# Streaming-encoder layer: the second block's tokens transposed by TensorE, weight deadlines as a chain, the first block's last tile in halves

**Profile.** The page is one execution under the profiler, slowest core; times in us unless marked ns, Lnnn a source line. Parts: engine busy times, 40 slices in busy tenths (PEclk is TensorE's granted clock), DMA queues, the critical chain, the costliest instruction groups (busy, mean ns, idle before and its releaser), DMA issues.

```text
span 1299.9 us, 27403 instructions; the slowest of 8 cores (1298.3 to 1299.9 us)
## 1 busy us (share of the span) xinstructions
PE 1267.5 (98%) x8316; PEld 597.5 (46%) x8316; DVE 967.2 (74%) x1772; ACT 743.3 (57%) x1091; POOL 513.2 (39%) x769
## 2 busy tenths in 40 slices
PE   6989999999999999999999999999999999999996
PEld 3434444444444444444444444444444444444443
DVE  2479976878777696776877777787777868868487
ACT  5765565665545565565654556565564565656562
POOL 2455442533334352443533434443344333424233
PEclk9989999999999999999999999999999999999998
DMA  9994323312233322223213223223223213232022
GB/s 289 321 241 123 88 72 86 90 42 74 74 83 91 90 63 53 83 75 87 82 37 87 78 78 90 60 72 67 82 81 90 68 48 85 74 86 58 10 74 74
DMA packets 126000, 117.15 MB, mean 90 GB/s; under 512 B 103200, under 2 KB 103200, under 8 KB 125728
## 3 DMA queue, kind: packets, MB, share of 16 engines
q1 hardware_dynamic: 125856, 115.40, 31.8%
HBM read 57.69 MB, written 33.55 MB: 70 GB/s over the span
## 4 chain that ended last, share of the span: by engine, by line
PE 94%; DMA 3%; POOL 1%; SPq 1%; ACT 1%; issue 1%; DVE 0%; POOLq 0%; DVEq 0%; ACTq 0%
PE mm L673 33%; PE sc L673 16%; PE mm L684 13%; PE mm L787 12%; PE sc L989 6%; PE sc L1045 5%; PE sc L684 4%; PE sc L787 4%; DMA xs<-w_in 3%; PE mm L856 0%; SPq L587 0%; POOL xs L956 0%; PE sc L856 0%; DMA xnT<-xhb 0%; ACT PT L1002 0%
## 5 line engine op out<-in xcount | busy, mean ns | idle before, releaser
L673 PE MATMUL mm<-xnT,w_in_sb 128*128 128x512 bf16 x2072 | 505.0, 380 | 5.7 <-POOL w_in_sb L511 4.0
L1002 ACT ACTIVATE PT<-sc 128x1024 bf16<-128x1024 f32 (+1 forms) x288 | 270.0, 1002 | 124.1 <-PE sc L989 123.1
L673 PEld LDWEIGHTS mm<-xnT,w_in_sb 128*128 128x128 bf16 x2072 | 195.6, 98 | 204.3 <-issue 19.3
L673 PE MATMUL sc<-xnT,w_in_sb 128*128 128x512 bf16 x1000 | 247.1, 379 | 0.0
L1045 PE MATMUL sc<-vA,PT 128*128 128x65 bf16 x2240 | 203.2, 193 | 1.9 <-DVE PT L1029 1.8
L1045 PEld LDWEIGHTS sc<-vA,PT 128*128 128x128 bf16 x2240 | 149.3, 97 | 109.3 <-issue 3.5
L1063 POOL TENSOR_TENSOR pvs<-pvs,rden 128x256 f32<-128x256 f32 x128 | 125.4, 980 | 161.3 <-DVE rden L1062 85.7
L1029 DVE TENSOR_TENSOR PT<-PT,etab 128x512 bf16<-128x512 bf16 (+1 forms) x304 | 119.8, 404 | 87.4 <-ACT PT L1002 83.3
L684 PE MATMUL mm<-w_in_sb,xnT 128*128 128x512 bf16 x768 | 183.9, 379 | 0.0
L787 PE MATMUL mm<-w_out_sb,yT 128*128 128x512 bf16 x720 | 174.2, 379 | 0.0
L673 PEld LDWEIGHTS sc<-xnT,w_in_sb 128*128 128x128 bf16 x1000 | 93.9, 98 | 102.5 <-issue 7.9
(11 more groups left out here) (120 smaller groups left out, 1487.3 us busy)
## 6 DMA issues: line engine op xcount, KB each, us to landing
xs<-x SPq DMA_DIRECT2D x64, 512.0 KB, 4.7
out<-xs SPq DMA_DIRECT2D x60, 512.0 KB, 3.1
xs<-w_in SPq DMA_DIRECT2D x20, 512.0 KB, 12.7
g1bc_sb<-w_in SPq DMA_DIRECT2D x4, 512.0 KB, 12.7
b1bc_sb<-w_in SPq DMA_DIRECT2D x4, 512.0 KB, 14.4
vA<-w_in SPq DMA_DIRECT2D x4, 512.0 KB, 14.0
yT<-ytok SPq DMA_TRANSPOSE x128, 2.3
out<-xs SPq DMA_DIRECT2D x8, 256.0 KB, 2.1
```

What stands on the lines that cost most here:

```text
L673: P.op("pe", lambda e, i=i, kc=kc: e.matmul(mm[i][:, :], lhsT=w_in_sb[:, kc, c0:c0 + 128], rhs=xnT[:, sl, kc, :], start=(kc == 0), stop=(k ...
L1002: P.op("act", lambda e, x=x, sp=sp, w=w: e.activation(out=PT[:, sp, :, 0:w], in_=sc[x][:, :, 0:w], func=AF.Exp, scale=0.125), reads=scr[x] ...
```

**Timings so far.**

| | before |
|---|---|
| time, median of 3 runs | 1301.56 us (1301.37 to 1301.79) |
| the profiled execution's own time | 1301.55 us |
| its span (slowest core) | 1299.9 us |
| spans of the 8 cores | 1298.3 to 1299.9 us |
| TensorE matmul busy | 1267.5 us (98%) |
| VectorE / ScalarE / GpSimd busy | 967.2 (74%) / 743.3 (57%) / 513.2 us (39%) |
| granted TensorE clock, mean of the core | 0.994 |

**Task.**

```python
def layer_norm(x, g, b): ...            # mean, variance over 1024, eps 1e-5, fp32
def chunk_attention(q, k, v, rel_bias): ...
    # 8 heads of 64; each chunk of 64 frames sees itself and 8 chunks before it;
    # bias by clipped relative distance, softmax
def short_gated_conv(bg, cg, h, conv_w, conv_b): ...   # bg * causal_conv3(cg * h), per channel
def mixer_layer(x, w_in, rel_bias, conv_w, conv_b, w_out):
    proj = jnp.einsum('bsd,de->bse', x, w_in)           # 1024 -> 8 x 512
    q, k, v, z_a, bg, cg, h, z_c = jnp.split(proj, 8, axis=-1)
    y_att = chunk_attention(heads(q), heads(k), heads(v), rel_bias) * jax.nn.silu(z_a)
    y_conv = short_gated_conv(bg, cg, h, conv_w, conv_b) * jax.nn.silu(z_c)
    return jnp.einsum('bse,ed->bsd', jnp.concatenate([y_att, y_conv], axis=-1), w_out)
def reference(x, ln0_g, ln0_b, w_in, rel_bias, conv_w, conv_b, w_out, ln_g, ln_b):
    x = layer_norm(x, ln0_g, ln0_b)                     # x: (32, 2048, 1024) fp32
    return layer_norm(2 ** 0.25 * x + mixer_layer(...), ln_g[0], ln_b[0])
```

**Patch.** The four tiles of block 1 are no longer turned by transposing DMAs. TensorE does it, in four units of 8 transposes into PSUM (`unit_T`), placed among the last convolution units of block 0; the affine of the entry LayerNorm is applied while ScalarE or VectorE copies PSUM to `xnT`, and the eight in-place VectorE passes fall away. Tiles 2 and 3 of block 1 get buffers of their own in the unused half of `gate`, and the normalising pass may go to VectorE as well. In the scheduler, weight and token loads of the start get deadlines as a serial chain: each has to be done a transfer's time before the next one's. The last tile of block 0 is loaded, normalised and turned in two halves, and the small constants are loaded after the tokens. The exponentiated bias table is tracked by head instead of as a whole. The scheduler's assumed queue time of a transposing DMA goes from 1.2/0.31 = 3.9 to 7.6 us per MB, which acts on the order in all blocks.

```diff
@@ -33,6 +33,8 @@
 DYN = True
 SPARE = 0.6
 FRAC = 0.5
+FRAC0 = 0.5
+CHAIN = True
 BEFORE = 14
 AFTER = 9
 LU = 2
@@ -50,6 +52,7 @@
 
 DMA_MB = 0.31
 PASSES = 3
+TR_MB = 7.6
 RISK = {"dma": 3.0, "sp": 1.5, "op": 0.3, "share": 0.2, "free": 8.0}
 EARLY = 10.0
 BACKLOG = 4.0
@@ -127,11 +130,15 @@
                 n["alap"] = 1e9
             n["at"] = t
         succ = [[] for _ in nodes]
+        link = 1e9
         for k in range(len(nodes) - 1, -1, -1):
             n = nodes[k]
             if not succ[k]:
                 n["alap"] = min(n["alap"], n["at"] + 60.0, t + 8.0)
             n["alap"] -= n.get("early", 0.0)
+            if n.get("chain"):
+                n["alap"] = min(n["alap"], link)
+                link = n["alap"] - n["mb"] / DMA_MB
             for d in n["deps"]:
                 succ[d].append(k)
                 nd = nodes[d]
...
-                dmaq = max(dmaq, s + 0.15) - n["mb"] * 1.2 / DMA_MB
+                dmaq = max(dmaq, s + 0.15) - n["mb"] * TR_MB
...
@@ -456,12 +463,20 @@
         n = b * TPB + t
         s = slot_of(b, t)
         P.dma("sp", lambda e: e.dma_start(out=xs[:, s, :], in_=x_d[n]), "xl%d" % s, writes=["xs%d" % s])
+        if b == 0:
+            P.nodes[-1]["chain"] = CHAIN
 
 
     load_tile(0, 0)
+    for t in range(1, TPB - 1):
+        load_tile(0, t)
+    for k in range(2):
+        P.dma("sp", lambda e, k=k: e.dma_start(
+            out=xs[:, TPB - 1, k * 512:(k + 1) * 512], in_=x_d[TPB - 1][:, k * 512:(k + 1) * 512]),
+            "xh%d" % k, writes=["xs%dh%d" % (TPB - 1, k)], mb=0.25)
+        P.nodes[-1]["chain"] = CHAIN
     P.dma("sp", lambda e: e.dma_start(out=cst[:], in_=cst_d), "cst", writes=["cst"], mb=0.02)
-    for t in range(1, TPB):
-        load_tile(0, t)
+    P.nodes[-1]["chain"] = CHAIN
 
...
@@ -486,8 +501,10 @@
             P.op("act", lambda e, h=h: e.activation(
                 out=etab[:, h, :], in_=rtab_sb[:, h * 256:(h + 1) * 256], func=AF.Exp,
                 bias=nrc[:, h:h + 1], scale=1.0),
-                reads=xn1 + ["nrc"], writes=["etab"], us=t_act(256, 1))
-        P.op("pool", lambda e: e.memset(etab[64:128, :, 0:64], 0.0), writes=["etab"], us=0.5)
+                reads=xn1 + ["nrc"], writes=["etab%d" % h], us=t_act(256, 1))
+            if h % 2:
+                P.op("pool", lambda e, h=h: e.memset(etab[64:128, h - 1:h + 1, 0:64], 0.0),
+                     writes=["etab%d" % (h - 1), "etab%d" % h], us=0.2)
 
     def scale_consts():
...
@@ -507,9 +524,12 @@
         buf, br = bufs[nbuf[0] % len(bufs)]
         nbuf[0] += 1
         P.dma("sp", lambda e: e.dma_start(out=buf, in_=src), "ws_" + br[0], writes=br)
+        P.nodes[-1]["chain"] = CHAIN
         v = buf.rearrange("p (a c) -> p a c", c=128) if len(dst.shape) == 3 else buf
-        P.any_op({"pool": (lambda e: e.tensor_copy(out=dst, in_=v), 1.25),
-                  "act": (lambda e: e.activation(out=dst, in_=v, func=AF.Copy), 1.05)}, reads=br, writes=[res])
+        copy = lambda e: e.tensor_copy(out=dst, in_=v)
+        P.any_op({"pool": (copy, 1.25), "dve": (copy, 1.2)} if nbuf[0] < 3 else {
+            "pool": (copy, 1.25), "act": (lambda e: e.activation(out=dst, in_=v, func=AF.Copy), 1.05)},
+            reads=br, writes=[res])
 
     def load_tab(dst, src, res, scaled=False):
         P.dma("sp", lambda e: e.dma_start(out=dst[:], in_=src), "tab_" + res, writes=[res])
@@ -528,6 +548,7 @@
                 if nblk > 1:
                     for t in range(TPB):
                         load_tile(1, t)
+                        P.nodes[-1]["chain"] = CHAIN
                 load_tab(ag0, g0bc_d, "ag0", True)
                 load_tab(ab0, b0bc_d, "ab0", True)
             cast_w(bufs, w_in_d[u], w_in_sb[:, :, u * 128:(u + 1) * 128], "w_in%d" % u)
...
     def xh(b, t):
-        if b == 0 and t >= 2:
+        if b <= 1 and t >= 2:
             return gate[:, 1, 2 * (t - 2):2 * (t - 2) + 2, :].rearrange("p a c -> p (a c)"), "gate1_%d" % t
         return xhb[:, t % 2, :], "xhb%d" % (t % 2)
...
         P.op("dve", lambda e: e.bn_stats(out=stats0[:, u, k, :], in_=xs[:, s, k * 512:(k + 1) * 512]),
-             reads=["xs%d" % s], writes=["stats0_%d" % u], us=0.7)
+             reads=["xs%dh%d" % (s, k) if b == 0 and t == TPB - 1 else "xs%d" % s],
+             writes=["stats0_%d" % u], us=0.7)
 
     def ln0_aggr(b, t):
         u = par(b, t)
...
         u = par(b, t)
         v, vr = xh(b, t)
-        P.op("act", lambda e: e.activation(out=v, in_=xs[:, s, :], func=AF.Identity,
-                                           bias=nmr0[:, t:t + 1], scale=rstd0[:, u:u + 1]),
-             reads=["xs%d" % s, "nmr0_%d" % t, "rstd0_%d" % u], writes=[vr], us=t_act(D, 2))
+        if b == 0 and t == TPB - 1:
+            half = ["xs%d" % s, "xs%dh0" % s, "xs%dh1" % s]
+            P.op("dve", lambda e: e.tensor_scalar(
+                out=v[:, 0:512], in0=xs[:, s, 0:512], scalar1=mv0[:, u, 0:1], scalar2=rstd0[:, u:u + 1],
+                op0=ALU.subtract, op1=ALU.mult),
+                reads=half + ["mv0_%d" % u, "rstd0_%d" % u], writes=[vr + "a"], us=0.6)
+            P.op("act", lambda e: e.activation(out=v[:, 512:D], in_=xs[:, s, 512:D], func=AF.Identity,
+                                               bias=nmr0[:, t:t + 1], scale=rstd0[:, u:u + 1]),
+                 reads=half + ["nmr0_%d" % t, "rstd0_%d" % u], writes=[vr + "b"], us=t_act(512, 2))
+            return
+        both = {"act": (lambda e: e.activation(out=v, in_=xs[:, s, :], func=AF.Identity,
+                                               bias=nmr0[:, t:t + 1], scale=rstd0[:, u:u + 1]), t_act(D, 2)),
+                "dve": (lambda e: e.tensor_scalar(out=v, in0=xs[:, s, :], scalar1=rstd0[:, u:u + 1],
+                                                  scalar2=nmr0[:, t:t + 1], op0=ALU.mult, op1=ALU.add), 1.2)}
+        P.any_op(both if b else {"act": both["act"]},
+                 reads=["xs%d" % s, "nmr0_%d" % t, "rstd0_%d" % u], writes=[vr])
 
     def second_T(t):
 
         ln0_xhat(1, t)
         acts.add((1, t))
-        v, vr = xh(1, t)
-        P.dma("sp", lambda e: e.dma_start_transpose(out=xnT[:, 1, :, t * 128:(t + 1) * 128], in_=v),
-              "tx%d" % t, reads=[vr], writes=["xnT1_%d" % t], mb=0.25, tr=True)
-
-    def second_affine(kc):
-        P.op("dve", lambda e: e.tensor_scalar(
-            out=xnT[:, 1, kc, :], in0=xnT[:, 1, kc, :], scalar1=g0T[:, kc:kc + 1], scalar2=b0T[:, kc:kc + 1],
-            op0=ALU.mult, op1=ALU.add),
-            reads=["cst"] + ["xnT1_%d" % t for t in range(TPB)], writes=["xnT1k%d" % kc], us=0.4)
-        P.nodes[-1]["early"] = 6.0 - 0.4 * kc
+
+    def unit_T(kp):
+        i = next_mm()
+        for kc in (2 * kp, 2 * kp + 1):
+            for t in range(TPB):
+                v, vr = xh(1, t)
+                P.op("pe", lambda e, i=i, kc=kc, t=t, v=v: e.transpose(
+                    mmb[i][:, kc % 2 * 512 + t * 128:kc % 2 * 512 + t * 128 + 128],
+                    v[:, kc * 128:(kc + 1) * 128], ident[:]),
+                    reads=[vr, "ident"], writes=["mm%d" % i], us=0.065)
+                yield
+        for kc in (2 * kp, 2 * kp + 1):
+            src = mmb[i][:, kc % 2 * 512:kc % 2 * 512 + 512]
+            P.any_op({"act": (lambda e, src=src, kc=kc: e.activation(
+                          out=xnT[:, 1, kc, :], in_=src, func=AF.Identity,
+                          bias=b0T[:, kc:kc + 1], scale=g0T[:, kc:kc + 1]), 0.77),
+                      "dve": (lambda e, src=src, kc=kc: e.tensor_scalar(
+                          out=xnT[:, 1, kc, :], in0=src, scalar1=g0T[:, kc:kc + 1], scalar2=b0T[:, kc:kc + 1],
+                          op0=ALU.mult, op1=ALU.add), 0.54)},
+                     reads=["cst"] + (["xnT1k0"] if kc else []),
+                     writes=["xnT1k%d" % kc, "mm%d" % i] + ([] if kc else xn1))
 
     def ln0_act(b, t):
         s = slot_of(b, t)
...
                     v[:, kc * 128:(kc + 1) * 128], ident[:]),
-                    reads=[vr, "ident"], writes=[tb[kc][1]], us=0.1)
+                    reads=[vr + ("" if t < TPB - 1 else "a" if kc < 4 else "b"), "ident"],
+                    writes=[tb[kc][1]], us=0.1)
             warm({1: 12, 2: 8}.get(t, 0))
         for kc in range(8):
             src = tb[kc][0]
@@ -658,7 +706,9 @@
     def xr(b, kc, t=None):
         if b == 0:
             return ["xnTk%d" % kc]
-        return (["xnT1k%d" % kc] if b == 1 else []) + ["xnT%d_%d" % (b % 2, tt) for tt in (range(TPB) if t is None else [t])]
+        if b == 1:
+            return ["xnT1k%d" % kc] + xn1
+        return ["xnT%d_%d" % (b % 2, tt) for tt in (range(TPB) if t is None else [t])]
 
     def wcol(c):
         if c < 8:
...
@@ -1186,7 +1240,9 @@
         elif b:
             units += conv[0] + conv[1] + conv[2] + qk[0] + qk[1] + conv[3] + qk[2] + za + qk[3]
         else:
-            units += conv[0] + conv[1] + conv[2] + conv[3] + qk[0] + qk[1] + qk[2] + za + qk[3]
+            tr = [unit_T(kp) for kp in range(4)]
```

(17 more changed lines are left out.)

**Predicted.** TensorE, busy 98% of the span, was taken to set the end, with only its first-block stops winnable. Terms: -6.7 + 1.7 + 0.7 - 0.6 + 1.0 = -3.9, so 1297.7 us, 8 in 10 within 1294.5 to 1301.5.

**Outcome.** The edit hardly moved the run time (+0.42%).

The changed kernel is slower: 1307.5 and 1307.9 us beside 1301.4 to 1301.8 us before, a ratio of 1.0042 with a 95% interval of 1.0026 to 1.0058, or 5.5 us. (Executions in which one die ran at a lower clock are left out of all ratios here.)

A forecast was written before the change was run, and what follows sets the result against it.

The forecast's parts named there:

- the stop gone: -6.7: End of the first block: TensorE's stop for the last weight, wait plus lowered clock, was to vanish, winning 6.7 us.
- The 3.99 us: End of the first block: TensorE, done at 76.29, waits 3.99 us for the cast of the last weight; counted as won.
- The clock: Over 80 to 88 us the granted clock's mean is 0.66, about 2.7 us of lost matmul time; counted as won.
- The 1.7 us for 32 transposes: Added TensorE work for the second block's tokens: 32 transposes of 128 columns at about 0.054 us each, +1.7 us.
- The 0.7 us for the last evictions: First projection of the second block waits for the last two evictions, one after the other on one bank: +0.7 us.
- The 0.6 us from halving the last tile: At the start, halving the last tile shortens the 1.24 us ScalarE pass to about half: -0.6 us.
- The chain: Weight loads' deadlines become a chain, nothing stands before them; with this the last weight was expected some 5 us earlier.
- "+1.0 given back": Over 100 to 104 us, a TensorE some 5 us earlier meets the same residual passes on busy VectorE: +1.0 us.
- The way to the other side: Evictions queue behind crowded VectorE and ScalarE, transposes stop TensorE about as long as the weight did, clock falls: 1303 us.

**Why the prediction was wrong.**

Forecast was 1297.7 us, 3.9 us faster; measured is 5.5 us slower. The main cause has two halves. The gain did not come: with the transposes moved to TensorE alone, the kernel took as long as before (ratio 1.0000, 0.9990 to 1.0011), since they cost TensorE 1.9 us of work and won back no more than 2.3 us of waits and halved clock in the first block (mean of the cores). And the loss comes with the other parts, through the order of work: each gives the list scheduler other deadlines, and TensorE then waits in new places. With the last tile of the first block in halves on top of the transposes the kernel took 1306.3 us, which is 3.9 of the 5.5 us, although the halves add no work for TensorE. In the full change the first block ends 3.3 us later on the mean of the cores, 2.3 us by more matmul work and 1.2 by more waiting, less 0.3 of halved clock; 2.7 us more are lost in the later blocks, which the diff doesn't touch. That an order alone can cost as much as was lost in the later blocks is shown by the kernel before with one assumed DMA figure of the scheduler changed and the same work: it took 1304.9 us (ratio 1.0017, 1.0007 to 1.0028), with 3.6 us lost behind the first block.

- **The step that failed: "the stop gone: -6.7".** The prediction took the wait of 3.99 us for the last weight, and the halved clock behind it, as time that comes back once the transposing DMAs no longer hold the SP queue. The queue did become free: the last weight was issued at 66.6 us instead of 71.1 (median of the cores). But its cast ended at 78.9 us instead of 78.4, since GpSimd, in its fixed order, now did the second block's normalisation first. And an earlier weight did not end the block earlier. With the transposes alone its cast ended at 76.1 us, and TensorE waited for ScalarE and VectorE in several pieces instead, 3.7 us between 60 and 100 us (4.7 before, median of the cores); the block ended at 113.7 us, not earlier than 113.4. With the transposing DMAs put back into the full change, the loads stood ahead of them in the queue and the cast ended at 75.6 us, but TensorE stopped up to 2.6 us for VectorE, and the block ended at 115.0 us. With the normalisation put ahead of the casts on GpSimd in the full change, the waits for tokens went and one of 5.05 us for VectorE came, whose statistics passes now stood ahead of the multiply that frees a PSUM bank; the kernel took 1311.2 us.
- **One core stood for eight.** The 3.99 us and the 2.7 us of halved clock were read on the slowest core, which was 0.8 us slower than the median one. From 60 us to the block's end the longest stop was 1.8 to 4.3 us on the others, and on four of them it was for VectorE's in-place affine and not for the weight. The halved clock cost 1.6 us on the mean of the cores, on one core nothing.
- **The clock.** That its fall costs 2.7 us on the core shown was read rightly, but it was counted as won. In the full change the granted clock over 80 to 88 us is still 0.87 on the core shown, after a string of short waits, and 1.3 us are lost to it on the mean of the cores. With the transposes alone its mean over 72 to 88 us was 1.00 on four cores and 0.89 on the other four.
- **The 1.7 us for 32 transposes** nearly held: transposes behind each other start 0.055 us apart, TensorE's busy time rose by 2.1 us, and the matmul work of the first block by 1.9 us with the transposes alone and 2.3 us in the full change. Alone, after a wait, one lasts 0.22 us.
- **The 0.7 us for the last evictions**, the copies of the transposed tokens out of PSUM, came out either way: in the full change the first projection of the second block waited 1.3 us for VectorE's eviction alone, with the transposes alone 0.2 us.
- **The 0.6 us from halving the last tile** did not come. The first projection does wait for the eviction of the last tile's tokens, before and after:

```profile
18.43 3.87 PE L673 MATMUL mm<-xnT,w_in_sb 128*128 128x512 bf16 x16 [0.63 <-ACT xnT L649]
```

```profile
18.25 3.93 PE L723 MATMUL mm<-xnT,w_in_sb 128*128 128x512 bf16 x16 [0.41 <-DVE xnT L700]
```

  But the normalising pass of that tile ends no earlier in two parts than in one: at 16.5 us instead of 16.3, and the first projection starts at 17.7 us instead of 17.8 (medians of the cores). Added to the transposes, the halves made the kernel 1306.3 us: the reshuffled VectorE order put a second statistics pass ahead of a multiply that TensorE needed, a wait of 2.24 us at 104 us instead of 0.65, and the clock fell after it on seven of eight cores. In the first block that is 1.5 us more idle time and 1.8 us more halved clock than with the transposes alone.
- **The chain** of deadlines for the loads was expected to help the last weight. It also put all four token tiles ahead of a weight that is needed at 63 us; TensorE waited 0.9 to 2.4 us for it in the full change, and without the chain not at all. Without the chain the kernel was still 1306.4 us.
- **"+1.0 given back"**, for a TensorE that comes earlier and meets a full VectorE, was the right sign in the wrong place. The wait beside a full VectorE was nearly the same as before (1.6 us at 106 us instead of 1.8 at 102). What was left out is that a list scheduler orders the whole program again.

The way to the other side that the prediction named, waits around the new transposes as long as the one for the weight and 1303 us, is what the transposes alone came nearest to (1302.9 us). Left open is how the loss beyond that divides among chain, halves and the smaller edits, since their effects don't add; and where 1.2 of the 2.7 us in the later blocks are lost.

**What to carry to other kernels.**

When all orders come from one scheduler, an edit is never local: before pricing the part that is changed, take an edit that changes no work and measure what another order costs; here that was 2 us, half of the gain that was forecast. A wait that ends with a late weight is only won if what stands next can be ready earlier too: here the weight's cast came 2 to 3 us earlier both with the transposes alone and with all but the transposes, and TensorE then waited for ScalarE and VectorE. Read a stop on all cores before pricing it. And look at when the last part of a halved operation ends: here it was no earlier than the whole.

**What the runs showed of the hardware.**

- The transposing DMAs of `xnT` in the steady blocks don't always land in the same time. Around 1020 us the two of one block took this from issue to landing in the kernel before and in the same kernel with one assumed figure of the scheduler changed (shortest, median, longest):

```profile
DMA to landing us min/median/max: 3.2/3.2/3.2
```

```profile
DMA to landing us min/median/max: 3.2/4.0/4.8
```

  All eight cores of the second kernel show a wait of TensorE of 1.3 to 1.9 us there; what held the DMA back was not tried.
- A single 128x128 transpose has a duration of 0.22 us, but transposes in a row start 0.055 us apart, as these lines of the kernel with the transposes alone show (two in each line, 0.11 us from line to line):

```profile
78.42 0.27 PE L592 MATMUL mm<-ident,gate 128*128 128x128 bf16 x2
78.53 0.28 PE L592 MATMUL mm<-ident,xhb 128*128 128x128 bf16 x2
```

  The Trainium skill, page "TensorE: Matmul & The Clock Gate", section "Part 4: PE-mode transpose", gives about 275 ns for such a transpose within a kernel. The trace has 220 ns for one alone, a fifth less. It also shows that such a duration is not the price of one in a row: at 0.055 us from start to start 32 of them take 1.8 us, not 32 x 0.275 = 8.8.
